# Weight buffers released in 2 MB halves, the first part sum moved behind the down projection, and x1 copied to plain order

### What is the reference?

```python
def reference(x, c, ...):
    ada = jax.nn.silu(c) @ w_ada[i] + b_ada[i]
    sh_m, sc_m, gt_m, sh_f, sc_f, gt_f = [a[:, None, :] for a in jnp.split(ada, 6, axis=-1)]
    h = rms_norm(x, g_pre_mix[i]) * (1 + sc_m) + sh_m
    y = token_mixer(h, ...)                      # ends in  ... @ w_out
    x = x + gt_m * rms_norm(y, g_post_mix[i])    # x1
    h = rms_norm(x, g_pre_ffn[i]) * (1 + sc_f) + sh_f
    y = hier_moe(h, ...)
    x = x + gt_f * rms_norm(y, g_post_ffn[i])

def hier_moe(h, ...):
    # combine: 256 x 32 gates, two of them not zero for each token
    a = jnp.einsum('td,edf->tef', t, w1)         # w1, w3: 32 x 2048 x 512
    b = jnp.einsum('td,edf->tef', t, w3)
    hid = jax.nn.silu(a) * b * cw[:, :, None]
    return jnp.einsum('tef,efd->td', hid, w2)    # w2: 32 x 512 x 2048
```

### What does the change do?

- Output projection: the last two weight units signal when half their last fill is done (`wout_half`), and the first halves of expert 0's and expert 1's w1 are loaded on that signal, the second halves as before.
- Expert tiles: the up-matmuls signal after 32 of 64 (`ab_half`). Loads of w1 and w2 start their first half on that count, and their second half on the old one. Loads of w3 are released as before, by the end of the down projection.
- Expert tiles, order: the part sum of token half 0 is moved from the next tile to behind this tile's down projection, on TensorE and VectorE. The part sum of half 1 takes its old place, the gathering of the next rows (`pick_rows`) comes behind the folding matmuls, and VectorE copies the gathered rows (xp) after the gating chain, not ahead of it.
- End: GpSimd copies x1 (both token halves, 128x2048 each) to plain order of columns into a ring buffer that is free after the last but one expert, and the final residual reads that copy. The last sums are issued in a shorter order.

The diff, without the declarations of semaphores:

```diff
@@ -307,6 +307,10 @@
 
             return {2: s3[:, 4096:4096 + D], 3: acc[:, :], 4: s4[:, D:2 * D]}[m]
 
+        def plain(t):
+
+            return stream[:, 4, D * (t + 1):D * (t + 2)]
+
         def fin_gained(t):
...
@@ -487,31 +491,35 @@
                         sp.wait_ge(ada_done, i - 3)
                     sp.dma_start(ada_quarter(i), w_ada[:, i % KD, 2 + i // KD, :]).then_inc(ada_in[i % 4], 16)
 
-            def first_load(n, w):
-                for j in range(2):
+            def first_load(n, w, js=(0, 1)):
+                for j in js:
                     sp.dma_start(half(ring(n), j), half(w, j)).then_inc(ring_in[n % RING][j], 16)
 
             def first_w2():
                 for j in range(2):
                     sp.dma_start(half(ring(2), j).rearrange("p (k n) -> p k n", k=2), w2[0][:, 2 * j:2 * j + 2, :]).then_inc(ring_in[2][j], 16)
 
+            sp.wait_ge(wout_half, 1)
+            first_load(0, w1[0], [0])
             sp.wait_ge(proj_ps, FILLS + 6)
-            first_load(0, w1[0])
+            first_load(0, w1[0], [1])
             sp.wait_ge(ada_done, 64)
             first_load(1, w3[0])
+            sp.wait_ge(wout_half, 2)
+            first_load(3, w1[1], [0])
             sp.wait_ge(proj_ps, FILLS + 8)
-            first_load(3, w1[1])
+            first_load(3, w1[1], [1])
             sp.wait_ge(x1_sb, TT)
             sp.wait_ge(x1_sq, 1)
             first_w2()
-            sp.wait_ge(log_ps, 1)
+            sp.wait_ge(log_ps, 2)
             first_load(4, w3[1])
             sp.wait_ge(route_sb, 1)
 
             def load_w1(e, r):
                 done = sp.value_load(cums[0:1, bass.ds(e - 1, 1)], min_val=1, max_val=MAX_TILES)
-                sp.wait_ge(ab_ps, done)
                 for j in range(2):
+                    sp.wait_ge(ab_ps if j else ab_half, done)
                     sp.dma_start(half(ring(r), j), half(w_unit(e, w1), j)).then_inc(ring_in[r % RING][j], 16)
 
             def load_w3(e, r):
@@ -757,6 +765,8 @@
                     for k in range(KD):
                         lhs = (oTa if k < 8 else oTb)[:, k % 8, P * t:P * t + P]
                         last = nc.tensor.matmul(bank(fill % 2), lhs, w[:, k, :], start=(k == 0), stop=(k == KD - 1))
+                        if t and u >= 2 and k == KD // 2 - 1:
+                            last.then_inc(wout_half, 1)
                     last.then_inc(proj_ps, 1)
                     fill += 1
...
@@ -779,7 +789,7 @@
                     for k in range(4 * j, 4 * j + 4):
                         lo = RT_W * (k % 2)
                         last = nc.tensor.matmul(bank(2)[lo:lo + RT_W, P * t:P * t + P], wrs[:, RT_N * k:RT_N * k + RT_W], x1T[:, k, P * t:P * t + P], start=(k < 2), stop=(k >= KD - 2))
-            last.then_inc(logT_ps, 1)
+            last.then_inc(log_ps, 1)
             pe.wait_ge(logT_sb, 1)
             for t in range(TT):
...
@@ -838,7 +848,6 @@
                 w2v = ring(r2).rearrange("p (k n) -> p k n", k=4)
                 with pe.Fori(lo, hi) as t:
                     pe.wait_ge(xe_sb, t + 1)
-                    pe.wait_ge(spread_sb, t + 1)
 
                     for k in range(0, KD, 2):
                         if k == KD // 2:
@@ -847,19 +856,20 @@
                         for g in range(4):
                             last = nc.tensor.matmul(bank(1)[32 * g:32 * g + 32, :], xe[:, k + g // 2, :], a13[g % 2][:, k + g // 2, :],
                                                     start=(k == 0), stop=(k == KD - 2))
+                        if k == KD // 2 - 2:
+                            last.then_inc(ab_half, 1)
                     last.then_inc(ab_ps, 1)
 
                     pe.wait_ge(ye_sb, t + 1)
+                    pe.wait_ge(spread_sb, t + 1)
                     pe.wait_ge(ysum_sb, 2 * t + 2)
-                    add_part(0, 4)
-                    pe.wait_ge(pick_sb, t + 2)
-                    pick_rows()
+                    add_part(1, 4)
                     pe.wait_ge(ab_sb, t + 1)
                     for c in range(4):
                         last = nc.tensor.matmul(bank(1, 4, RT_W)[:, c, :], ab[:, P * c:P * c + P], cst[:, C_PAIR:C_PAIR + RT_W], start=True, stop=True)
                     last.then_inc(h_ps, 1)
-                    pe.wait_ge(ysum_sb, 2 * t + 3)
-                    add_part(1, 4)
+                    pe.wait_ge(pick_sb, t + 2)
+                    pick_rows()
                     pe.wait_ge(rows_sb, t + 2)
                     pe.wait_ge(gated_sb, t + 1)
                     for t2 in range(TT):
@@ -874,6 +884,10 @@
                             last = nc.tensor.matmul(bank(2)[32 * g:32 * g + 32, :], hid[:, k, :], w2v[:, k, 512 * g:512 * g + 512],
                                                     start=(k == 0), stop=(k == 3))
                     last.then_inc(ye_ps, 1)
+                    pe.wait_ge(spread_sb, t + 2)
+                    pe.wait_ge(ysum_sb, 2 * t + 3)
+                    pe.wait_ge(ye_sb, t + 2)
+                    add_part(0, 4)
 
 
             with pe.Fori(0, NE // RING) as i:
@@ -883,18 +897,14 @@
                 expert(NE // RING, b)
 
             total = pe.value_load(cums[0:1, NE:NE + 1], min_val=NE, max_val=MAX_TILES)
-            pe.wait_ge(spread_sb, total + 1)
-            pe.wait_ge(ysum_sb, 2 * total + 2)
+            pe.wait_ge(xe_sb, total + 1)
+            pe.wait_ge(ysum_sb, 2 * total + 1)
             pe.nop(nofuse=True)
 
             def earlier_sum(g):
                 nc.tensor.matmul(ps[:, g, :], ident, ysum[1][:, 512 * g:512 * g + 512], start=True, stop=False)
 
-            earlier_sum(0)
-            pe.wait_ge(ye_sb, total + 1)
-            pe.nop(nofuse=True)
-            add_part(0, 4)
-            for g in range(1, 4):
+            for g in range(4):
                 earlier_sum(g)
             add_part(1, 0, True)
...
@@ -1265,10 +1275,7 @@
                 normed().then_inc(pick_sb, 1)
                 dve.wait_ge(part_ps, 2 * t + 1)
                 dve.wait_ge(ysum_sb, 2 * t + 2)
-                collect(0, 4)
-                dve.wait_ge(rows_ps, t + 2)
-                V.tensor_copy(xp, bank(0)).then_inc(rows_sb, 1)
-
+                collect(1, 4)
                 dve.wait_ge(h_exp, t + 1)
                 hp = bank(1, 4, RT_W)
                 V.tensor_scalar_add(eh, eh, 1.0).then_inc(h_t, 1)
@@ -1278,22 +1285,21 @@
                 V.tensor_tensor(eh, hp[:, :, 0:ROWS], eh, ALU.mult).then_inc(h_t, 1)
                 dve.wait_ge(h_t, 3 * t + 3)
                 V.tensor_tensor(hid, hp[:, :, ROWS:2 * ROWS], eh, ALU.mult).then_inc(hid_sb, 1)
+                dve.wait_ge(rows_ps, t + 2)
+                V.tensor_copy(xp, bank(0)).then_inc(rows_sb, 1)
                 dve.wait_ge(xe_ps, t + 2)
                 V.tensor_tensor(xe4, xe_ps4, by_column(4), ALU.mult).then_inc(xe_t, 1)
                 dve.wait_ge(xe_t, t + 2)
                 V.tensor_tensor(xe4, xe4, by_column(3), ALU.add).then_inc(xe_sb, 1)
                 dve.wait_ge(part_ps, 2 * t + 2)
-                collect(1, 4)
-
-            dve.wait_ge(part_ps, 2 * total + 1)
+                dve.wait_ge(ysum_sb, 2 * t + 3)
+                collect(0, 4)
+
             dve.wait_ge(ysum_sb, 2 * total + 2)
-            dve.nop(nofuse=True)
-            collect(0, 4)
-            dve.wait_ge(ysum_sb, 2 * total + 3)
             dve.wait_ge(g2_in, 16)
             dve.nop(nofuse=True)
             link(V.tensor_tensor(fin_gained(0), ysum[0], g2b, ALU.mult))
-            dve.wait_ge(part_ps, 2 * total + 2)
+            dve.wait_ge(part_ps, 2 * total + 1)
             dve.nop(nofuse=True)
             for j in range(2):
                 V.tensor_tensor(fin_gained(1)[:, 1024 * j:1024 * j + 1024].rearrange("p (g n) -> p g n", g=2), ps[:, 2 * j:2 * j + 2, :],
@@ -1302,12 +1308,12 @@
 
             def residual(t):
 
+                dve.wait_ge(plain_sb, t + 1)
                 dve.wait_ge(fin_rs, t + 1)
                 link(V.reciprocal(st[:, 80 + t:81 + t], st[:, 70 + t:71 + t]))
                 for q in range(4):
                     c = slice(512 * q, 512 * q + 512)
-                    now = fin_gained(t)[:, c].rearrange("p (q k) -> p q k", k=KD)
-                    V.scalar_tensor_tensor(out=now, in0=now, scalar=st[:, 80 + t:81 + t], in1=by_model(t)[:, 32 * q:32 * q + 32, :],
+                    V.scalar_tensor_tensor(out=fin_gained(t)[:, c], in0=fin_gained(t)[:, c], scalar=st[:, 80 + t:81 + t], in1=plain(t)[:, c],
                                            op0=ALU.mult, op1=ALU.add).then_inc(fin_sb, 1)
 
...
@@ -1507,7 +1513,7 @@
                 A(ye, bank(2), ACT.Copy).then_inc(ye_sb, 1)
 
             A(st[:, 83:84], cst[:, C_HALF:C_HALF + 1], ACT.Sqrt)
-            act.wait_ge(ysum_sb, 2 * total + 3)
+            act.wait_ge(ysum_sb, 2 * total + 2)
             act.nop(nofuse=True)
             A(stream[:, 4, 0:D], ysum[0], ACT.Square, accum_out=st[:, 66:67]).then_inc(fin_sq, 1)
...
@@ -1596,6 +1602,13 @@
```

(17 more changed lines are left out.)

### What does the profiler show before the change?

The page is one execution under the profiler, slowest core; times in us unless marked ns, Lnnn a source line. Parts: engine busy times, 40 slices in busy tenths (PEclk is TensorE's granted clock), DMA queues, the critical chain, the costliest instruction groups (busy, mean ns, idle before and its releaser), DMA issues.

```text
span 1520.2 us, 18000 instructions
## 1 busy us (share of the span) xinstructions
PE 1192.0 (78%) x7075; PEld 537.6 (35%) x7076; DVE 730.6 (48%) x977; ACT 178.1 (12%) x437; POOL 37.0 (2%) x66
## 2 busy tenths in 40 slices
PE   4799999999999998856756765775666579989755
PEld 4688544744444454212212211221221123333211
DVE  5776257777585635522432342243233226655526
ACT  3111132221111120000000000000000001110002
POOL 1001200000000001000000000000000000000000
PEclk9899999999999997978887887888788779999978
DMA  9999977898778778999999999999999999999995
GB/s 354 392 383 384 334 287 311 316 351 323 272 287 348 294 335 342 424 426 424 427 427 424 427 427 426 423 427 428 424 427 426 426 425 429 421 425 427 427 426 204
DMA packets 101636, 581.93 MB, mean 383 GB/s; under 512 B 6648, under 2 KB 31504, under 8 KB 57824
## 3 DMA queue, kind: packets, MB, share of 16 engines
q1 hardware_dynamic: 98000, 571.50, 92.2%
q10 hardware_dynamic: 2384, 7.77, 1.3%
q0 software_dynamic: 1216, 2.17, 0.5%
HBM read 579.29 MB, written 2.13 MB: 382 GB/s over the span
## 4 chain that ended last, share of the span: by engine, by line
PE 52%; DMA 34%; DVE 9%; SPq 2%; issue 1%; ACT 1%; POOL 0%; DVEq 0%; ACTq 0%
DMA stream<-in_w 32%; PE ps L848 12%; PE ps L674 11%; PE ps L759 7%; PE ps L874 6%; PE ps L593 5%; PE ps L804 3%; DMA stream<-in_w_ada 2%; PE ps L810 2%; PE ps L859 2%; SPq L463 2%; PE ps L671 1%; DVE cst L1276 1%; DVE wk L947 1%; DVE stream L1000 1%
## 5 line engine op out<-in xcount | busy, mean ns | idle before, releaser
L848 PE MATMUL ps<-stream,wk 128*32 128x512 f32 x2304 | 310.1, 699 | 251.3 <-DMA stream<-in_w 242.1
L1228 DVE TENSOR_TENSOR acc<-ps,acc 128x2048 f32<-128x2048 f32 x37 | 84.8, 2291 | 554.2 <-PE ps L810 554.2
L848 PEld LDWEIGHTS ps<-stream,wk 128*32 128x32 f32 x2304 | 87.2, 126 | 472.1 <-issue 470.0
L674 PE MATMUL ps<-stream 128*128 128x512 f32 x448 | 197.5, 594 | 0.3 <-PE ps L593 0.3
L874 PE MATMUL ps<-stream,cst 128*32 128x512 f32 x1152 | 131.1, 595 | 14.6 <-DVE cst L1280 14.6
L593 PE MATMUL ps<-stream 128*128 128x256 f32 x512 | 117.7, 393 | 2.2 <-ACT stream L1358 2.2
L674 PEld LDWEIGHTS ps<-stream 128*128 128x128 f32 x448 | 83.3, 190 | 99.2 <-issue 98.5
L759 PE MATMUL ps<-stream 128*128 128x512 f32 x256 | 112.3, 600 | 3.1 <-ACT stream L1462 1.8
L593 PEld LDWEIGHTS ps<-stream 128*128 128x128 f32 x512 | 100.8, 198 | 16.9 <-issue 2.2
L947 DVE SCALAR_TENSOR_TENSOR wk<-stream,cc,wk 128x768 f32<-128x768 f32 (+1 forms) x90 | 83.6, 929 | 11.1 <-DMA stream<-in_w_ada 8.5
L1501 ACT ACTIVATE wk<-ps 128x512 f32<-128x512 f32 x36 | 21.5, 597 | 549.9 <-PE ps L848 549.9
(11 more groups left out here) (258 smaller groups left out, 857.5 us busy)
## 6 DMA issues: line engine op xcount, KB each, us to landing
stream<-in_w SPq DMA_DIRECT2D x192, 2048.0 KB, 34.8
stream<-in_w_ada SPq DMA_DIRECT2D x64, 1024.0 KB, 5.5
stream<-in_w_in SPq DMA_DIRECT2D x8, 4096.0 KB, 16.6
stream<-in_w_ada SPq DMA_DIRECT2D x64, 384.0 KB, 10.0
stream<-in_w_out SPq DMA_DIRECT2D x4, 4096.0 KB, 15.4
stream<-in_w_ada SPq DMA_DIRECT2D x16, 512.0 KB, 9.4
stream<-in_w_in SPq DMA_DIRECT2D x4, 2048.0 KB, 14.3
stream<-in_w_in SPq DMA_DIRECT2D x2, 3072.0 KB, 16.2
```

Source lines behind the costliest of these rows:

```text
L674: last = nc.tensor.matmul(bank(fill % 2), hT[:, k, P * half:P * half + P], w[:, k, :], start=(k == 0), stop=(k == KD - 1))
L848: last = nc.tensor.matmul(bank(1)[32 * g:32 * g + 32, :], xe[:, k + g // 2, :], a13[g % 2][:, k + g // 2, :], start=(k == 0), stop=(k == K ...
L1228: V.tensor_tensor(y4, ps[:, b0:b0 + 4, :], y4, ALU.add).then_inc(ysum_sb, 1)
```

### How long did it take before?

| | |
|---|---|
| time, median of 3 | 1523.38 us (1520.29 to 1523.55) |
| profiled execution, its own time | 1522.02 us |
| its span in the profile | 1520.2 us |
| TensorE matmuls | 1192.0 us, 78% of the span |
| VectorE | 730.6 us, 48% |
| ScalarE, GpSimd | 178.1 us (12%), 37.0 us (2%) |
| DMA | 581.93 MB, mean 383 GB/s over the span |
| chain that ended last | TensorE 52%, DMA 34%, VectorE 9% |

### What was predicted before the run?

The prediction took the kernel to be bound by transfers where the change acts; -3.4 (start) + 1.0 (last tile) - 0.4 (part sum) - 2.8 (tail) = -5.6 us takes 1523.4 to about 1517.8; predicted 1517.5 us, range 1512 to 1522.

### Faster or slower?

Change in run time: +1.0%.

The changed kernel takes 1537.63 us (median of 4, 1536.39 to 1541.94) against 1523.47 us before: 1.0101 of the time before, 95% interval 1.0087 to 1.0116. That is about 14 us slower, where about 6 us faster was forecast. The profiled execution of it took 1541.94 us, the longest of the four and 4 us above their median; its span is 1540.1 us, 19.9 us over the span before.

A forecast was written before the change was run, and what follows sets the result against it.

The forecast's parts named there:

- The stream stays full, so the end moves by what the start gains.: Stream of weight loads: transfers stay the limit, so an earlier start moves the end by the same -3.4 us.
- The length of the tile: New order of the tile: costed for the last tile only, +1.0 us, and -0.4 us for the part sum.
- The way to slower that the forecast named: Expert tiles: w3 buffers released 1.0 us later in each of 36 starve the stream, near 1550 us; unlikely, slower 0.05.
- A transfer already queues for over 30 us: Weight loads: the queueing time given as reason why later w3 releases were unlikely to starve the stream.
- The start of the stream: First expert tile: w1 released after 32 of 64 up-matmuls starts the stream earlier by their second half, 3.4 us.
- the first w1 halves only move idle time: First two w1 buffers: loading early halves only moves idle DMA time, since the first expert tile waits for routing.
- The residual: Tail: x1 in plain order saves about 3.2 us over eight quarters, less a little for output issues: -2.8 us.
- The last tile: Last expert tile: xp copy and transposes now follow the gating chain, the moved row pick wins back some: +1.0 us.
- The part sum behind the down projection: Last expert tile: issuing the part sum directly behind the down projection saves 0.4 us.

### Why was the prediction wrong?

The main cause of the loss is the new order of the work in a tile: it makes a tile 2.6 us longer on TensorE, and 3.6 us where a new expert follows (16.73 to 20.29 us back to back). Where experts with two tiles stand together, this turns a kernel bound by transfers into one bound by TensorE: ten tiles of six experts took 207.1 us after the change, while the loads of six experts take 177 us, the time that these tiles took before. The transfers then stand still for 22 us in all between 1300 and 1420 us. With that order alone the kernel of before took 1547.5 us instead of 1523.5; with everything of the change but that order it took 1517.3 us; and with every expert cut to one tile the changed kernel took 1516.1 us against 1522.5 for the kernel before with the same cut. With only the part sum of half 0 left behind the down projection, and the rest of the order put back, the ten tiles took 185.8 us and the kernel 1519.3 us.

Point by point:

- "The stream stays full, so the end moves by what the start gains." This is the step that failed. It was read from 700 to 1000 us, where every expert has one tile and TensorE is busy for 189 of 300 us. From 1300 to 1400 us TensorE was busy for 94.57 of 100 us before the change. An average of one stretch was carried over to another with another limit. The page before shows it in the busy tenths of TensorE, which rise from 5 to 7 in the middle of the expert stage to 8 and 9 near its end. The Trainium skill, "Perfetto Trace Analysis", section "Optimization Strategy", says that kernels can have several regimes in which the most-contended engine changes; the trace of the changed kernel agrees: from 700 to 1000 us the DMA share is 1.01 and TensorE is busy for 63% of the time, and from 1400 to 1440 us the DMA share is 0.72 and TensorE is busy for 86%.
- The length of the tile. For the last tile the forecast counted about 1.0 us ahead of the down projection and counted the part sum behind it as a gain of 0.4 us for the tail. In the run of two-tile experts 0.60 us were measured ahead of it. The term left out is the one behind it: the part sum needs ScalarE's copy of the result, so 0.61 + 0.14 us of wait and 1.14 us of matmuls now stand between the down projection and the next tile, and 0.94 us of issue ahead of a new expert, 2.83 us in all. Left out too was what TensorE's 2.0 us wait for the xp copy can bring: in three of the ten tiles the down projection behind it ran in part at a granted clock of 0.50 (1.2 GHz) and took 4.66 to 5.34 us instead of 3.64, 4.2 us in all. In the kernel that keeps only the part sum of half 0 behind the down projection this wait is gone, and all ten took 3.64 us. Before, the old part sum stood where ScalarE's copy had long been done, and the next tile's matmuls followed the down projection at once.
- The way to slower that the forecast named, a later release of w3 buffers in each of 36 tiles and a time near 1550 us, had the right kind of cause, a ring that runs dry, but the wrong place. Nothing is lost in one-tile experts: the stream moves 426 GB/s up to 1300 us. "A transfer already queues for over 30 us" held there, and not in the run of two-tile experts: from issue to landing a 2 MB load took 38.9 us (median) from 700 to 1000 us before the change, but 23.8 us from 1300 to 1440 us, and 16.2 us there after it. In that run such an expert takes TensorE 39.7 to 43.8 us against 29.5 us of loads.
- The start of the stream: forecast 3.4 us earlier, measured 2.9 (an expert's tile at 1004.71 us instead of 1007.65). Its mechanism was right, and so was that the first w1 halves only move idle time: from 520 to 530 us the transfers rise from 68 to 297 GB/s, and from 580 to 590 us they fall from 375 to 262.
- The residual: forecast 2.8 us, measured 2.0 (from its start to the end 11.1 us before, 9.0 after). A quarter went from 1.03 to 0.69 us, not to 0.6, and the eight output transfers end 3.4 us behind the last quarter instead of 2.7. The Trainium skill, "SBUF — State Buffer", section "Door 1: The DMA port swizzle", says that each access that goes to a new 16-byte line of SBUF pays a penalty. The old residual read x1 in steps of 512 bytes, and the trace agrees, with 4.10 against 2.74 us for four quarters. GpSimd's copies take 7.3 us while VectorE has little to do, and cost nothing that a run shows.
- The last tile: forecast +1.0, measured +1.8 us up to the down projection (15.4 to 17.2 us; 0.7 of it lies in the 64 up-matmuls, 9.97 us instead of 9.23), and the down projection itself 4.76 us instead of 3.64. With one tile for each expert it was +0.5 us and 3.64 us. The part sum behind the down projection saved 0.3 us of the tail, where 0.4 was forecast.

The balance of the two profiles: -2.9 us for the start, +22.2 us for the holes up to the last expert (its up-matmuls begin at 1499.50 us instead of 1480.23), +0.6 us behind that, 19.9 us of span. The profiled execution was 4 us slower than the median of its kernel; how the 14 us between the medians divide was not measured. The release by halves and GpSimd's copies are no cause: with both, the kernel in the old order was 6 us faster. What stays open is why the kernel before with each down projection computed twice, a tile of nearly the same 20.2 us, lost 34 us of transfer between 1240 and 1440 us and not 22. In its run TensorE waited 6.05 us for weights and then took 9.42 us for up-matmuls of 7.05, which is 8.4 us; why the ring ran that empty is not shown. Which part of the order ahead of the down projection costs most was not separated either.

### What carries over to other kernels?

In a loop over data of uneven size, find the stretch in which the second engine is closest to the first, and cost a change there; the average of the loop tells how much slack there is on the whole, not where it ends. Compare the back-to-back time of a piece of work with the time of the loads that its buffers must cover: here, against 177 us of loads, ten tiles of 16.7 us fitted, ten that took 185.8 us left 4 us of idle transfers, and ten that took 207.1 us left 22. A piece of work that waits for another engine's copy belongs where that copy is long done: moved right behind its producer, it puts the copy, itself and the next issue onto the path.

### What did the runs show of the hardware that was not expected?

- In the run of two-tile experts TensorE had nothing issued for 0.82 to 0.94 us (1.41 us ahead of expert 25, where a new pass of the loop over five experts begins) between a short group (eight matmuls, 1.14 us) that had waited for ScalarE, and the first matmuls of the next expert (1385.48 to 1386.43 us). Before the change the same step, behind 32 matmuls of 3.64 us, showed no gap, and within an expert there was none after the change either. That reading the expert's bounds is what is uncovered there is argued from the code, not shown by a run.
- In the last tile of the changed kernel TensorE waits 2.0 us for the xp copy, and the granted clock reads 0.50 from 1516 to 1518 us (the level of 1.2 GHz); the down projection then takes 4.76 us instead of 3.64. The same wait stands in each of the ten tiles of the run, and behind three of them the down projection took 5.34, 5.13 and 4.66 us. With one tile for every expert the clock stays at 1.00 in the last tile. Which tile meets the lower clock is not explained by a run.
